# Block in two halves: the first modulation split by columns, the first four pieces as half sums, and named weight slots

## The edit

The weight blocks get named slots instead of a fixed rotation. The order becomes condition blocks 0 and 2, the upper half (input rows 0 to 511) of `w_in` blocks 0 and 1, condition blocks 1 and 3, and the lower halves of `w_in` 0 and 1. The first 512 channels are modulated once condition blocks 0 and 2 are summed, and the first four pieces are accumulated in four banks, each in two half sums over 512 channels. Condition blocks 4 to 11 all pass through slot 2, which is also that of `w_in` block 0 before them and of `w_gmlp_up` behind them. Blocks 1 and 3 have no rows left to TensorE (before: two and one). Condition block 8 moves from the part ahead of attention into its loop, and the transposes of the spatial weights move behind piece 5.

```diff
@@ -50,15 +50,19 @@
-STREAM = [("c", 0), ("c", 1), ("c", 2), ("c", 3), ("in", 0), ("in", 1), ("c", 4), ("in", 2), ("c", 5), ("c", 6),
-          ("in", 3), ("c", 7), ("in", 4), ("c", 8), ("in", 5), ("c", 9), ("in", 6), ("c", 10), ("in", 7), ("c", 11),
-          ("in", 8), ("ua", 0), ("ug", 0), ("o", 0), ("o", 1)]
-SLOT = {b: n % SLOTS for n, b in enumerate(STREAM)}
-TURN = {b: n // SLOTS for n, b in enumerate(STREAM)}
+PLACES = [(("c", 0), 0), (("c", 2), 1), (("in", 0), 2), (("in", 1), 3), (("c", 1), 0), (("c", 3), 1), (("in", 2), 0),
+          (("in", 3), 1), (("c", 4), 2), (("in", 4), 3), (("c", 5), 2), (("in", 5), 0), (("c", 6), 2), (("c", 7), 2),
+          (("in", 6), 1), (("c", 8), 2), (("in", 7), 3), (("c", 9), 2), (("in", 8), 0), (("c", 10), 2), (("ua", 0), 1),
+          (("c", 11), 2), (("o", 0), 3), (("ug", 0), 2), (("o", 1), 0)]
+STREAM = [b for b, _ in PLACES]
+SLOT = dict(PLACES)
+TURN = {b: sum(SLOT[e] == SLOT[b] for e in STREAM[:n]) for n, b in enumerate(STREAM)}
+BEFORE = {b: next((e for e in reversed(STREAM[:n]) if SLOT[e] == SLOT[b]), None) for n, b in enumerate(STREAM)}
+C_PLACE = {n: p for p, n in enumerate([0, 2, 1, 3, 4, 5, 6, 7, 8, 9, 10, 11])}
...
 PIECES = 18
-TE_ROWS = {0: 2, 1: 2, 2: 2, 3: 1}
+TE_ROWS = {0: 2, 1: 0, 2: 2, 3: 0}
 DVE_ROWS = (1, 3, 5)
@@ -169,13 +173,13 @@
         bank += [h_ps[:, 0:BLK], h_ps[:, BLK:D]]
-        PIECE_BANKS = (0, 1)
+        PIECE_BANKS = (0, 1, 2, 3) + 7 * (0, 1)
         SCORE_BANKS = (2, 3)
...
         XT_BANKS, HT_BANKS = (2, 3, 4, 5), ((6, 7), (4, 5))
-        WT_BANKS = (2, 3, 4, 5, 6, 2)
+        WT_BANKS = (4, 5, 6, 2, 3, 4)
         Q_BANK, S_BANK = 0, 1
@@ -188,8 +192,8 @@
         w_arrived = [sem(f"w_arrived{i}") for i in range(SLOTS)]
-        c_first = {n: sem(f"c{n}_first") for n in (2, 3)}
-        in0_first = sem("in0_first")
+        c_first = {n: sem(f"c{n}_first") for n in (2, 1, 3)}
+        in_first = [sem(f"in{n}_first") for n in range(2)]
         ln1_in = sem("ln1_in")
@@ -266,15 +270,15 @@
             sp.dma_start(x_sb[:], x[0].rearrange("(t p) d -> p t d", p=P)).then_inc(x_in, 16)
-            for n, b in enumerate(STREAM):
+            for b in STREAM:
                 kind, i = b
-                if n >= SLOTS:
-                    old, j = STREAM[n - SLOTS]
+                if BEFORE[b] is not None:
+                    old, j = BEFORE[b]
                     if old == "c":
-                        sp.wait_ge(cacc_ready, j + 1)
-                        if j in TE_ROWS:
-                            sp.wait_ge(cond_sum, j + 1)
+                        sp.wait_ge(cacc_ready, C_PLACE[j] + 1)
+                        if TE_ROWS.get(j):
+                            sp.wait_ge(cond_sum, C_PLACE[j] + 1)
                     elif old == "in":
@@ -284,14 +288,17 @@
-                    if b in (("c", 2), ("c", 3)):
-                        sp.dma_start(dst[:, 0:KC // 2, :], src[:, 0:KC // 2, :]).then_inc(c_first[i], 16)
+                    early = c_first.get(i) if kind == "c" else in_first[i] if kind == "in" and i < 2 else None
+                    if early is not None:
+                        sp.dma_start(dst[:, 0:KC // 2, :], src[:, 0:KC // 2, :]).then_inc(early, 16)
                         dst, src = dst[:, KC // 2:KC, :], src[:, KC // 2:KC, :]
-                    if b == ("in", 0):
-                        sp.dma_start(dst[:, :, 0:SEQ], src[:, :, 0:SEQ]).then_inc(in0_first, 16)
-                        dst, src = dst[:, :, SEQ:BLK], src[:, :, SEQ:BLK]
-                    sp.dma_start(dst, src).then_inc(w_arrived[SLOT[b]], 16)
-                if b == ("c", 4):
+                    if early is None or kind == "c":
+                        sp.dma_start(dst, src).then_inc(w_arrived[SLOT[b]], 16)
+                    if b == ("c", 3):
+                        for n in range(2):
+                            later = slot(("in", n)).rearrange("p (k n) -> p k n", k=KC)[:, KC // 2:KC, :]
+                            sp.dma_start(later, w_of["in"][:, KC // 2:KC, n * BLK:(n + 1) * BLK]).then_inc(w_arrived[SLOT[("in", n)]], 16)
+                if b == ("in", 4):
                     sp.dma_start(cond[:].rearrange("p a n -> p (a n)"),
@@ -395,8 +402,8 @@
             act.wait_ge(xT_ready, 1)
-            act.wait_ge(mod1_ready, 2)
             for r in (0, 2):
+                act.wait_ge(mod1_ready, 2 + r)
                 for m in range(2):
@@ -428,7 +435,7 @@
                 act.wait_ge(piece_ready, n + 1)
-                src = bank[PIECE_BANKS[n % 2]][:]
+                src = bank[PIECE_BANKS[n]][:]
                 two = slice(2 * half, 2 * half + 2)
@@ -449,11 +456,8 @@
                 piece(n)
-                if n == 3:
-                    save_wT(0)
-                    save_wT(1)
                 if n == 5:
-                    for m in range(2, 6):
+                    for m in range(6):
                         save_wT(m)
@@ -597,15 +601,16 @@
                     dve.wait_ge(w_arrived[SLOT[b]], 16 * (TURN[b] + 1))
-                if n >= 2:
-                    dve.wait_ge(cond_sum, n - 1)
+                place = C_PLACE[n]
+                if place >= 2:
+                    dve.wait_ge(cond_sum, place - 1)
                 w = slot(b).rearrange("p (k n) -> p k n", k=KC)
-                acc = cacc[:, n % 2, :]
+                acc = cacc[:, place % 2, :]
                 link(V.tensor_scalar(acc, w[:, 0, :], c_col[:, 2, 0:1], None, ALU.mult))
...
                     if n in c_first and k == KC // 2:
-                        dve.wait_ge(w_arrived[SLOT[b]], 16)
+                        dve.wait_ge(w_arrived[SLOT[b]], 16 * (TURN[b] + 1))
                     ins = V.scalar_tensor_tensor(out=acc, in0=w[:, k, :], scalar=c_col[:, 2, k:k + 1], in1=acc,
@@ -623,25 +628,25 @@
-            for n in range(4):
-                cond_block(n)
-            dve.wait_ge(cond_sum, 4)
-            V.tensor_copy(mod1[:, 0, :], bank[COND_BANK][:, 0:KC]).then_inc(mod1_ready, 1)
-            V.tensor_scalar(mod1[:, 1, :], bank[COND_BANK][:, KC:2 * KC], 1.0, None, ALU.add).then_inc(mod1_ready, 1)
-            dve.wait_ge(mod1_ready, 2)
-            dve.wait_ge(xT_ready, 1)
             for r in (1, 3):
+                cond_block(r // 2)
+                cond_block(2 + r // 2)
+                dve.wait_ge(cond_sum, r + 1)
+                ks = slice(2 * r - 2, 2 * r + 2)
+                V.tensor_copy(mod1[:, 0, ks], bank[COND_BANK][:, ks]).then_inc(mod1_ready, 1)
+                V.tensor_scalar(mod1[:, 1, ks], bank[COND_BANK][:, KC + 2 * r - 2:KC + 2 * r + 2], 1.0, None, ALU.add).then_inc(mod1_ready, 1)
+                dve.wait_ge(mod1_ready, r + 1)
+                dve.wait_ge(xT_ready, 1)
                 for m in range(2):
...
-            for n in range(4, 9):
+            for n in range(4, 8):
                 cond_block(n)
...
                     cond_save(n - 1)
-            cond_save(8)
+            cond_save(7)
@@ -694,13 +699,14 @@
                     V.tensor_scalar(pj[:, cols], pj[:, cols], asum[:, 1, j, t:t + 1], None, ALU.mult).then_inc(probs_ready, 1)
-                if j in (0, 2, 4):
-                    cond_block(9 + j // 2)
+                if j in (0, 2, 4, 6):
+                    cond_block(8 + j // 2)
                 if j in (3, 5, 7):
-                    cond_save(8 + j // 2)
+                    cond_save(7 + j // 2)
                 if j == 5:
...
             save_gate(1)
+            cond_save(11)
@@ -929,21 +935,20 @@
                 w = slot(b).rearrange("p (k n) -> p k n", k=KC)
-                pe.wait_ge(w_arrived[SLOT[b]], 16)
+                place = C_PLACE[n]
+                if TE_ROWS[n]:
+                    arrived(b)
                 for m in range(BLK // P):
...
                                  start=False, stop=False, skip_group_check=True)
-                pe.wait_ge(cacc_ready, n + 1)
+                pe.wait_ge(cacc_ready, place + 1)
                 for m in range(BLK // P):
                     k = n * (BLK // P) + m
-                    last = T.matmul(bank[COND_BANK][:, k:k + 1], cacc[:, n % 2, m * P:(m + 1) * P], ones[:, 0:1],
+                    last = T.matmul(bank[COND_BANK][:, k:k + 1], cacc[:, place % 2, m * P:(m + 1) * P], ones[:, 0:1],
                                     start=False, stop=True, skip_group_check=True)
                 last.then_inc(cond_sum, 1)
-            for n in range(4):
-                cond_columns(n)
@@ -968,42 +973,68 @@
                 w = slot(("in", b)).rearrange("p (k n) -> p k n", k=KC)
-                if n == 0:
-                    pe.wait_ge(in0_first, 16)
-                elif half == 0 or n == 1:
+                if half == 0:
                     arrived(("in", b))
-                if n >= 2 and 0 in parts:
+                if n >= 4 and 0 in parts:
                     pe.wait_ge(piece_saved, n - 1)
-                dst = bank[PIECE_BANKS[n % 2]]
+                dst = bank[PIECE_BANKS[n]]
                 if b in (IN_V, IN_GV):
...
```

(56 more changed lines are left out.)

## What the kernel has to compute

```python
mod = cs @ w_cond[l] + b_cond[l]                 # 1024 x 6144
sh1, sc1, gt1, sh2, sc2, gt2 = jnp.split(mod, 6, axis=-1)
h = _layernorm(x) * (1 + sc1) + sh1
z = h @ w_in[l]                                  # 1024 x 4608
q, k, v, gu, gv, ga, gg = jnp.split(z, IN_SPLITS, axis=-1)
attn = _moba_attention(q, k, v)                  # 8 heads of 64
sgu = _chunked_sgu(gu, gv, ...)
merged = sigmoid(ga) * (attn @ w_attn_up[l]) + sigmoid(gg) * (sgu @ w_gmlp_up[l])
x = _layernorm(ALPHA * x + (1 + gt1) * (merged @ w_out[l])) * ln1_g[l] + ln1_b[l]
h = _layernorm(x) * (1 + sc2) + sh2
x = _layernorm(ALPHA * x + (1 + gt2) * _peer(h, ...)) * ln2_g[l] + ln2_b[l]
```

## Where the time went without the edit

| | us |
|---|---|
| median time of 3 runs (933.13 to 934.52) | 934.0 |
| the profiled execution's own time | 933.08 |
| its span in the profile | 931.3 |
| PE busy | 783.7 (84%) |
| DVE busy | 606.8 (65%) |
| POOL busy | 491.0 (53%) |
| ACT busy | 192.5 (21%) |
| HBM read over the span | 336.87 MB, 363 GB/s with the writes |

### Profiler output for the unedited kernel

How to read it: one execution, slowest core, us unless ns; L and a number is a source line. 1 busy time by engine, 2 the same in 40 slices (tenths; PEclk the granted TensorE clock), 3 DMA queues, 4 the chain that set the end, 5 groups by cost and what they waited for, 6 DMA issues and landing times.

```text
span 931.3 us, 8411 instructions
## 1 busy us (share of the span) xinstructions
PE 783.7 (84%) x2726; PEld 454.3 (49%) x2726; DVE 606.8 (65%) x1359; ACT 192.5 (21%) x483; POOL 491.0 (53%) x529
## 2 busy tenths in 40 slices
PE   5999999999959598797979778796978879696974
PEld 4876588787625254353535334352534435352322
DVE  6326586316589958658585856748585765788556
ACT  1012122210232313122121213212121312213111
POOL 1000000000277777777777777777677677777670
PEclk8699999999979798997989898897989799897987
DMA  9999985484499999999999999999999999999993
GB/s 347 365 375 328 337 302 214 181 265 142 156 396 409 409 400 410 409 410 409 409 409 409 409 407 408 406 407 410 366 411 410 409 409 409 409 394 409 406 410 157
DMA packets 112282, 338.48 MB, mean 363 GB/s; under 512 B 9184, under 2 KB 20976, under 8 KB 112112
## 3 DMA queue, kind: packets, MB, share of 16 engines
q0 software_dynamic: 73728, 268.47, 72.7%
q1 hardware_dynamic: 35936, 67.11, 20.3%
q10 hardware_dynamic: 2576, 2.37, 0.8%
HBM read 336.87 MB, written 1.05 MB: 363 GB/s over the span
## 4 chain that ended last, share of the span: by engine, by line
PE 37%; POOL 27%; DMA 13%; issue 11%; DVE 10%; ACT 1%; SPq 0%; DVEq 0%; POOLq 0%; ACTq 0%
POOL ring L351 27%; PE bank L1159 15%; DMA ring<-in_peer_u_dram,small 12%; PE bank L987 11%; PE bank L1090 3%; PE bank L980 3%; DVE ring L832 3%; DMA ring<-in_w_cond_dram 2%; PE bank L1104 1%; DVE ln L609 1%; PE h_ps L953 1%; DVE small L777 1%; DVE small L780 1%; DVE small L778 1%; DVE small L779 1%
## 5 line engine op out<-in xcount | busy, mean ns | idle before, releaser
L832 DVE CUSTOM_DVE_ANT_0 ring<-ring,h_ps 128x1024 f32<-128x1024 f32 x256 | 312.0, 1221 | 181.1 <-DMA ring<-in_peer_u_dram,small 170.8
L351 POOL DMA_INDIRECT ring<-in_peer_u_dram,small x256 | 246.9, 964 | 281.0 <-DVE small L813 203.2
L1159 PE MATMUL bank<-ring,small 128*128 128x512 f32 x512 | 262.7, 678 | 118.5 <-ACT small L519 118.5
L351 POOL DMA_INDIRECT ring<-in_peer_v_dram,small x256 | 240.1, 938 | 96.9 <-issue 63.7
L1159 PEld LDWEIGHTS bank<-ring,small 128*128 128x128 f32 x512 | 110.8, 220 | 260.8 <-issue 260.8
L1159 PE MATMUL bank<-ring,h_sb 128*128 128x512 f32 x500 | 219.9, 598 | 5.2 <-ACT h_sb L519 5.2
L1159 PEld LDWEIGHTS bank<-ring,h_sb 128*128 128x128 f32 x500 | 94.7, 192 | 120.4 <-issue 120.4
L987 PE MATMUL bank<-hT,ring 128*128 128x256 f32 x448 | 101.9, 387 | 1.1 <-ACT hT L402 1.1
L987 PEld LDWEIGHTS bank<-hT,ring 128*128 128x128 f32 x448 | 85.9, 194 | 16.2 <-issue 4.4
L1123 PEld LDWEIGHTS bank<-hT,wpq 128*128 128x128 f32 x512 | 59.6, 192 | 7.6 <-issue 7.2
L1123 PE MATMUL bank<-hT,wpq 128*128 128x128 f32 x512 | 59.9, 275 | 0.3 <-ACT hT L418 0.3
(11 more groups left out here) (159 smaller groups left out, 509.3 us busy)
## 6 DMA issues: line engine op xcount, KB each, us to landing
ring<-in_w_cond_dram SPq DMA_DIRECT2D x10, 2048.0 KB, 13.8
ring<-in_w_in_dram SPq DMA_DIRECT2D x8, 2048.0 KB, 13.1
wpq<-in_w_peer_q_dram SPq DMA_DIRECT2D x8, 1024.0 KB, 12.0
ring<-in_w_cond_dram SPq DMA_DIRECT2D x4, 1024.0 KB, 14.6
ring<-in_w_out_dram SPq DMA_DIRECT2D x2, 2048.0 KB, 10.8
ring<-in_peer_u_dram,small POOLq DMA_INDIRECT x256, 8.2
ring<-in_peer_v_dram,small POOLq DMA_INDIRECT x256, 8.3
ring<-in_w_in_dram SPq DMA_DIRECT2D x2, 1024.0 KB, 15.4
```

Of the source, the lines that this page charges most:

```text
L351: nc.gpsimd.indirect_dma_start(out=dst[e], out_offset=None, in_=table[0], in_offset=bass.IndirectOffsetOnAxis(ap=idx[:, k:k + 1], axis=0)) ...
L832: V.tensor_tensor_reduce(u_ring[e], u_ring[e], h_ps[:], 1.0, 0.0, ALU.mult, ALU.add, acol[:, g, e:e + 1]).then_inc(dots_done, 1)
L1159: last = T.matmul(bank[ACC_BANKS[t][m]][:], diag_of(p, g)[:, e, :], v_ring[e][:, m * BLK:(m + 1) * BLK], start=False, stop=end, skip_group ...
```

## On the chip

Run time went up by 1.1%.

The changed kernel takes 943.77 us (median of 6 runs, 942.43 to 945.39), where the kernel before takes 933.41 us: a ratio of 1.0113, 95% interval 1.0099 to 1.0127, or 10.4 us slower. Its profiled execution took 942.76 us with a span of 941.0 us.

A forecast was written before the change was run, and what follows sets the result against it. Up to the first gather TensorE sets the end, its start set by condition blocks through DMA (about 375 GB/s) and VectorE. Start gain given back, +0.3 + 1.1 + 1.6 = +3.0 us: 937.0 us, range 931.0 to 941.0.

The forecast's parts named there:

- The gain at the start: Half sums ahead of attention: TensorE begins near 24 us, four pieces end near 56 instead of 63.9 us, about 7.7 us gained.
- The gain is given back at the sum of block 7: Before the first scores: block 7 ready near 112.6 us, TensorE waits some 9 us, goes on about 113.5 against 113.25 us.
- the landing of block 5: Load stream ahead of attention: some 28.5 MB lie up to condition block 5, which lands near 78 us.
- the two loads that followed: After condition block 5 lands: two lone loads of 8.3 us each, in turn with the multiplications, up to block 7.
- the three multiplications: After condition block 5 lands: three multiplications of 6.0 us, in turn with two loads, make block 7 ready near 112.6 us.
- The lowered clock: After TensorE's wait for block 7: the idle stretch may lower the clock again, counted as 1.6 us.
- One sum more in the attention loop: Attention loop: the sum of condition block 8, now inside it, adds 1.1 us.

## Review

### Why the prediction had the direction right and the size wrong

The main cause of the measured outcome, 10.4 us slower: condition blocks 4 to 7 all pass through one slot of the ring, so the load of each begins only when the block before it has been multiplied. Block 7 is therefore ready at 119.05 us, TensorE, which has its ten pieces done at 102.9 us, stands 15.57 us for it, and no score is computed before. This was shown by moving blocks. With block 7 alone in another slot, in the same order of loads, the wait was 5.41 us and the kernel took 935.1 us. With all later blocks spread over the slots and two input blocks moved behind block 7, the half sums as they were, the wait was 0.88 us and the kernel took 927.88 us. The change as made took 943.77 us, and the kernel before 933.27 us beside these two runs.

Point by point:

- *The gain at the start* was foretold as 7.7 us, with the four pieces ending near 56 us. They ended at 56.1 us instead of 63.9: right. The gain can reach the end: with the slots spread these pieces ended at 57.5 us, and the kernel was 5.4 us faster than before.
- *The gain is given back at the sum of block 7* was right as a mechanism, and its size was the step that failed. The prediction put block 7 ready at 112.6 us and the wait at some 9 us; measured were 119.05 us and 15.57 us. Three kinds of term made up that figure. First, the landing of block 5, by 28.5 MB at some 375 GB/s, was put at 78 us and was 81.29 us (3.3 us off). The count and the rate were good, since the trace has 28.54 MB moved by 78.0 us. But not all of it belonged to block 5 and to what was issued ahead of it: input block 5 was issued 0.6 us behind it (70.69 us), and when block 5 had landed, 29.80 MB had moved. Second, the two loads that followed were priced as lone loads of 8.3 us, from one row of an up-projection. They took 9.15 us (87.32 to 96.47) and 10.6 us (102.50 to 113.13), 3.2 us more together. The load of that row was of another weight, and it was not alone: a half of `w_out` was issued 0.42 us behind it. The trace of the kernel before has a nearer case, a condition block that met an almost idle queue (DMA share 0.09 in 79 to 80 us), with an input block behind it: VectorE began on it 10.6 us after its issue.

```profile
79.44 0.55 SPq L293 DMA_DIRECT2D ring<-in_w_cond_dram  x1
80.03 0.66 SPq L293 DMA_DIRECT2D ring<-in_w_in_dram  x1
...
90.08 0.49 DVE L604 TENSOR_SCALAR ln<-ring,c_col 128x512 f32<-128x512 f32 x1 [7.34 <-DMA ring<-in_w_cond_dram]
```

Third, the three multiplications, put at 6.0 us each, took 5.9 to 6.0. So 6.5 us of error came from DMA times alone. One more step was missed: before TensorE may sum block 7, VectorE has to save the sum of block 6, and it does so behind block 7's multiplication (0.68 us at 119.05).
- *The lowered clock* was put at 1.6 us. TensorE stood from 104.3 us; the granted clock fell to the lower level, 1.2 GHz (0.50 in 110 to 120 us), and the first four groups behind the wait took 3.2 us longer than at full clock: 2.04 against 1.10 us, 0.79 against 0.48, 1.06 against 0.59, 8.65 against 7.17. With TensorE kept busy in the wait by 15.6 us of matmuls whose result is not used, the clock stayed at 1.00 and the first gather came about 3.0 us earlier than a slightly earlier block 7 explains; the time of the whole kernel fell by 1.6 us, which the intervals do not separate from none. A wait of 5.4 us (block 7 in another slot) was followed by the same slow groups: 2.05 and 8.86 us for the first and last of them. The Trainium skill, in the page TensorE: Matmul & The Clock Gate (Part 1), says that the throttled state is the default and activity releases it. The trace agrees around this wait: the clock is 0.50 while TensorE stands and 1.00 in 130 to 140 us, when it is busy throughout. Ahead of TensorE's first matmul (0 to 10 us) the row reads 1.00, so the default itself cannot be seen here.
- *One sum more in the attention loop* (block 8), put at 1.1 us, is there: four sums of 1.02 to 1.13 us run in the loop where three ran before.

From the first scores to the first gather the changed kernel takes 139.0 us (121.86 to 260.88) and the kernel before 136.0 us (113.18 to 249.15). The two runs in which the clock stayed up (slots spread, TensorE kept busy) both take 136.8 us there. So of the 3.0 us some 0.8 are the extra sum, and 2.2 are the part of the clock's loss behind 121.86 us. The prediction's 1.1 and 1.6 us for these two were near. The other 8.7 us of the 11.7 at the first gather lie ahead of the first scores, where the prediction had 0.3 us: 6.5 us of the difference are the DMA times above, and the rest is the save (119.05 to 119.88 us) and the sum of block 7 at the low clock (2.04 instead of 1.02 us).

The Trainium skill names double-buffering, so that DMA overlaps compute, among its general rules (Trainium Kernel Development and Optimization, Best Practices). The windows agree from the other side: with one buffer for the condition blocks the DMA share falls to 0.49 in 90 to 100 us and 0.61 in 100 to 120 us, where the kernel before has 1.05 in 90 to 100 and 0.95 in 100 to 110 us.

### What to carry to other kernels

Price a buffer that is used by one block after the other as load plus use for every block (here 9 to 11 us plus 6 us), follow the chain of them to the first instruction that needs its last block, and compare that time with when the engine that waits there is free. For the load take rows of the same kind of load in the same surroundings, and the spread of them, not one row of another weight: over two loads the difference was 3.2 us here. A head start at the front of a kernel is worth what the last wait ahead of the next stage lets through.

### What the runs showed that had not been expected

Loads of the same 2 MB into an idle queue differ by up to 1.7 us. In the changed kernel block 6, with no load behind it, took 9.15 us from issue to landing. Blocks 7, 8 and 9, each with an input block issued 0.6 us behind it, took 10.6, 8.9 and 9.9 us. With another condition block behind it (block 7 in another slot, 88.35 to 97.66 us) block 6 took 9.3 us. While block 7 landed, the DMA engines moved 3.06 MB, of which the block itself is 2.10 MB; while block 6 landed they moved 2.11 MB. So a load can give way to one issued behind it, but the pairing alone does not settle how long it takes, and what does was not tested.
